# Routing order: identity products, router, slot tables and bias transfers placed differently

**Trace summary.** The page is one execution under the profiler, slowest core; times in us unless marked ns, Lnnn a source line. Parts: engine busy times, 40 slices in busy tenths (PEclk is TensorE's granted clock), DMA queues, the critical chain, the costliest instruction groups (busy, mean ns, idle before and its releaser), DMA issues.

```text
span 1796.9 us, 20846 instructions
## 1 busy us (share of the span) xinstructions
PE 1440.0 (80%) x8548; PEld 865.1 (48%) x8548; DVE 546.2 (30%) x917; ACT 393.7 (22%) x588; POOL 152.4 (8%) x128
## 2 busy tenths in 40 slices
PE   5899978767775767667765776688899999889999
PEld 2884542212221222112211222166799988879997
DVE  3584340000000000000000000058365557635554
ACT  3413310000000000000000000056443336653331
POOL 1830000000000000000000000014400000620000
PEclk7998969687877687787788676799999999899999
DMA  9856539999999999999999999972245544224552
GB/s 378 242 194 232 236 152 417 429 428 429 428 429 428 429 428 429 428 428 429 429 429 428 429 428 428 425 265 94 81 154 187 187 155 149 93 94 154 189 187 103
DMA packets 79811, 542.80 MB, mean 302 GB/s; under 512 B 6547, under 2 KB 9884, under 8 KB 51859
## 3 DMA queue, kind: packets, MB, share of 16 engines
q1 hardware_dynamic: 75888, 535.92, 73.4%
q0 software_dynamic: 2160, 5.84, 1.3%
q10 hardware_dynamic: 1714, 0.36, 0.1%
HBM read 541.01 MB, written 1.08 MB: 302 GB/s over the span
## 4 chain that ended last, share of the span: by engine, by line
DMA 46%; PE 44%; DVE 3%; issue 3%; ACT 2%; POOL 1%; ACTq 1%; DVEq 0%; SPq 0%; POOLq 0%
DMA ring<-in_w_down 22%; DMA ring<-in_w_up 22%; PE bank L1255 9%; PE bank L1256 9%; PE bank L1257 9%; PE bank L1563 3%; PE bank L1580 3%; PE bank L1490 2%; DMA ring<-in_w_in 1%; PE bank L1285 1%; PE bank L1453 1%; PE bank L1432 1%; PE bank L1376 1%; PE bank L1424 1%; POOL big_parts L676 1%
## 5 line engine op out<-in xcount | busy, mean ns | idle before, releaser
L1563 PE MATMUL bank<-ring,low 128*32 128x512 f32 x2016 | 327.5, 797 | 154.9 <-DMA ring<-in_w_up 128.3
L1563 PEld LDWEIGHTS bank<-ring,low 128*32 128x32 f32 x2016 | 67.7, 133 | 397.6 <-DMA ring<-in_w_up 204.2
L1580 PE MATMUL bank<-ring,low 128*32 128x512 f32 x1008 | 177.4, 843 | 94.7 <-DMA ring<-in_w_down 86.0
L1027 ACT ACTIVATE low<-bank 128x512 f32<-128x512 f32 x16 | 9.6, 597 | 856.7 <-PE bank L1563 856.7
L838 ACT ACTIVATE ring_parts<-ring 128x4096 fp32r<-128x4096 f32 (+3 forms) x46 | 151.4, 3299 | 208.1 <-DMA ring<-in_mlp_w_up 94.0
L1870 DVE TENSOR_TENSOR ring_parts<-ring,ring_parts 128x4096 fp32r<-128x4096 f32 (+2 forms) x35 | 148.4, 4244 | 143.7 <-ACT ring_parts L838 143.6
L1255 PE MATMUL bank<-feat_parts,ring_parts 128*128 128x256 f32 x608 | 176.9, 291 | 10.6 <-DVE feat_parts L1938 4.1
L1256 PE MATMUL bank<-feat_parts,ring_parts 128*128 128x256 f32 x640 | 184.8, 289 | 0.0
L1257 PE MATMUL bank<-feat_parts,ring_parts 128*128 128x256 f32 x640 | 184.7, 289 | 0.0
L2207 DVE TENSOR_TENSOR low<-low,bank 128x512 f32<-128x512 f32 x16 | 11.0, 688 | 473.3 <-PE bank L1563 473.3
L1580 PEld LDWEIGHTS bank<-ring,low 128*32 128x32 f32 x1008 | 33.3, 133 | 221.5 <-DMA ring<-in_w_down 142.8
(11 more groups left out here) (350 smaller groups left out, 2005.6 us busy)
## 6 DMA issues: line engine op xcount, KB each, us to landing
ring<-in_w_gate SPq DMA_DIRECT2D x64, 2048.0 KB, 25.8
ring<-in_w_down SPq DMA_DIRECT2D x63, 2048.0 KB, 26.2
ring<-in_w_up SPq DMA_DIRECT2D x62, 2048.0 KB, 23.1
ring<-in_mlp_w_up SPq DMA_DIRECT2D x16, 2048.0 KB, 8.0
ring<-in_mlp_w_down SPq DMA_DIRECT2D x16, 2048.0 KB, 7.8
ring<-in_w_mod SPq DMA_DIRECT2D x12, 2048.0 KB, 15.5
ring<-in_w_in SPq DMA_DIRECT2D x3, 2048.0 KB, 14.1
ring<-in_a_w_in SPq DMA_DIRECT2D x3, 2048.0 KB, 16.2
```

Of the source, the lines that this page charges most:

```text
L1563: last = pe.matmul((GATE if i < 4 else UP)[32 * j:32 * j + 32, :], xsT[:, k, :], held(n, 2)[:, kk, 512 * j:512 * j + 512], start=(k == 0), ...
L1580: last = pe.matmul(TURN[32 * g:32 * g + 32, :], hidT[:, c, 32 * j:32 * j + 32], held(n, 4)[:, c, 512 * d:512 * d + 512], start=(j == 0 and ...
```

**Old kernel.**

| what | value |
|---|---|
| time, median of 3 | 1796.44 us (1796.42 to 1798.3) |
| the profiled execution's own time | 1798.76 us |
| span of its trace | 1796.9 us |
| TensorE busy | 1440.0 us (80%) |
| DMA share, GB/s in 290.5 to 1172 us | 1.01, 428 |
| DMA share, GB/s in 258 to 265 us | 0.01, 2 |
| granted clock in 60 to 83 us | 1.00 |
| granted clock in 83 to 98 us | 0.77 |
| granted clock in 234.8 to 240.8 us | 0.50 |
| granted clock in 240.8 to 245.9 us | 0.99 |
| granted clock in 258 to 265 us | 0.50 |

**Reference program.**

```python
h = modulate(rms_norm(x, norm_mix_g[l]), sh1, sc1)
hc = modulate(rms_norm(ctx, norm_mix_g[l]), csh1, csc1)
u, q, k, v = jnp.split(h @ w_in[l], splits, axis=-1)
k_c, v_c = jnp.split(hc @ w_in[l][:, splits[1]:], 2, axis=-1)
y_conv = conv_mixer(u, conv_w[l], conv_b[l], conv_ln_g[l], conv_ln_b[l])
y_attn = na_attention(q, k, v, k_c, v_c, rpb[l], idx)
x = x + g1 * (jnp.concatenate([y_conv, y_attn], axis=-1) @ w_out[l])
h2 = modulate(rms_norm(x, norm_ffn_g[l]), sh2, sc2)
x = x + g2 * ec_moe(h2, w_router[l], w_gate[l], w_up[l], w_down[l])

def ec_moe(h, w_router, w_gate, w_up, w_down):
    cap = EC_FACTOR * T // N_EXPERTS
    aff = jax.nn.softmax((h @ w_router).astype(jnp.float32), axis=-1)
    wts, tok = lax.top_k(jnp.swapaxes(aff, 1, 2), cap)
    xs = h[bidx, tok]
    hid = jax.nn.silu(jnp.einsum('becd,edf->becf', xs, w_gate)) * jnp.einsum('becd,edf->becf', xs, w_up)
    y = jnp.einsum('becf,efd->becd', hid, w_down) * wts[..., None].astype(h.dtype)
    return jnp.zeros_like(h).at[bidx, tok].add(y)
```

**Modification.** In GpSimd's program the low part of k's weights is made before the first bias transfers, and that of v's before the last sixteen. The modulation product that stood behind the v projection stands behind the first two score groups. The four identity products that bring x into the sums are spread over four places: two between the transposes of the two token tiles, one behind the affinities' transposes, one behind the slot positions. ScalarE evicts `x2T1` and `x2T3`, VectorE `x2T0` and `x2T2`. The router product goes by k outside and token tile inside, and waits for each pair as it is turned. Both slot tables `G` are written before the weighted ones, each with a signal, and expert 0's gather goes by token tile outside and waits for each table.

```diff
--- before.py
+++ after.py
@@ -696,15 +696,14 @@
             pool.wait_ge(sem("w_high"), 1)
             low_a, raw_a, high_a = a_parts(1)
             pool.tensor_tensor(low_a, raw_a, high_a.bitcast(F32), ALU.subtract).then_inc(sem("w_low_in"), 1)
-            for name in "gq":
+            for name in "gqk":
                 weights_low(proj[name])
             pool.wait_ge(chunk_used, proj["g"] + 1)
             bias_rows(0)
             bias_rows(1)
-            weights_low(proj["k"])
+            weights_low(proj["v"])
             bias_rows(2)
             bias_rows(3)
-            weights_low(proj["v"])
 
             pool.wait_ge(*banks.filled("lg"))
             gf = I["norm_final_g"].rearrange("(a d) -> a d", a=1)
@@ -1014,6 +1013,12 @@
 
             warm_root()
             rms("r2", x, xn, D, lambda t: [(sem("x1"), t + 1)])
+            for i in (1, 3):
+                act.wait_ge(*banks.filled(f"x2T{i}"))
+                for k in (2 * i, 2 * i + 1):
+                    last = act.activation(hA[:, k, :], bk(f"x2T{i}")[:, (k % 2) * T:(k % 2 + 1) * T], ACT.Identity,
+                                          bias=B2[:, k:k + 1], scale=A2[:, k:k + 1])
+                last.then_inc(banks.drain_sem(f"x2T{i}"), 1)
 
             act.wait_ge(sem("lg_max"), 1)
             for t in range(NT):
@@ -1218,10 +1223,12 @@
 
                 ins.then_inc(chunk_used if banks.at[name][3] is not None else banks.fill_sem(name), 1)
 
-            def turn_tokens(src, name, n=4, order=ident, ready=None):
+            def turn_tokens(src, name, n=4, order=ident, ready=None, between=None):
 
 
                 for t in range(NT):
+                    if t and between:
+                        between()
                     if ready:
                         pe.wait_ge(sem(ready), t + 1)
                     for i in range(n):
@@ -1348,7 +1355,7 @@
                         token_major_split(f"v{i}", hx[i // 2], split_as(proj["v"], KD, 512), (i % 2) * P, 512)
                 if name == "a":
                     turn_tokens(ctxt, "cT", ready="rc_xn")
-                else:
+                elif name != "v":
                     mod_products(1, "gqkv".index(name))
 
             def mod_broadcast(i):
@@ -1378,6 +1385,7 @@
 
                 score_group(0)
                 score_group(1)
+                mod_products(1, 3)
                 for i in range(N_AT + 1):
                     if i + 2 < N_AT:
                         score_group(i + 2)
@@ -1493,20 +1501,24 @@
                             end(last, name)
 
 
-            turn_tokens(xn, "x2T", ready="r2_xn")
-
-            banks.wait_all_free(pe, "sums", range(4, 8))
-            for t in range(NT):
+            def sum_begin(t, d):
+                banks.wait_all_free(pe, "sums", [4 + 2 * t + d])
+                pe.matmul(SUM[2 * t + d][:, :], ident, x[:, t, 512 * d:512 * d + 512], start=True, stop=False,
+                          skip_group_check=True)
+
+            def first_sums():
                 for d in range(2):
-                    pe.matmul(SUM[2 * t + d][:, :], ident, x[:, t, 512 * d:512 * d + 512], start=True, stop=False,
-                              skip_group_check=True)
-            pe.wait_ge(*drained("x2T3"))
+                    sum_begin(0, d)
+
+            turn_tokens(xn, "x2T", ready="r2_xn", between=first_sums)
             pe.wait_ge(sem("ld_wr"), 16)
             banks.wait_free(pe, "lg")
-            for t in range(NT):
-                for k in range(KD):
+            for k in range(KD):
+                if k % 2 == 0:
+                    pe.wait_ge(*drained(f"x2T{k // 2}"))
+                for t in range(NT):
                     last = pe.matmul(bk("lg")[:, t * N_EXP:(t + 1) * N_EXP], hA[:, k, t * P:(t + 1) * P], wr[:, k, :],
-                                     start=(k == 0), stop=(k == KD - 1))
+                                     start=(k == 0 and t == 0), stop=(k == KD - 1), skip_group_check=True)
             end(last, "lg")
 
             banks.wait_free(pe, "ab2")
@@ -1521,6 +1533,7 @@
             for t in range(NT):
                 last = pe.transpose(bk("affT")[0:N_EXP, t * P:(t + 1) * P], aff[:, t, :], ident)
             end(last, "affT")
+            sum_begin(1, 0)
             pe.wait_ge(sem("chosen"), 1)
             banks.wait_free(pe, "mkT")
             for t in range(NT):
@@ -1533,17 +1546,19 @@
             pe.matmul(bk("pos")[:, 0:N_EXP], tri, mk[:, 0, :], start=True, stop=True)
             pe.matmul(bk("pos")[:, N_EXP:2 * N_EXP], ones, mk[:, 0, :], start=True, stop=False)
             end(pe.matmul(bk("pos")[:, N_EXP:2 * N_EXP], tri, mk[:, 1, :], start=False, stop=True), "pos")
+            sum_begin(1, 1)
 
 
             banks.wait_all_free(pe, "experts", range(4))
-            pe.wait_ge(sem("slots"), 1)
-            def expert(e, first, turn):
-
-                for k in range(KD):
-                    for t in range(NT):
+            def expert(e, first, turn, slots=None):
+
+                for t in range(NT):
+                    if slots:
+                        pe.wait_ge(slots, t + 1)
+                    for k in range(KD):
                         last = pe.matmul(MISC[:, k * CAP:(k + 1) * CAP],
                                          xn[:, t, 2 * P * (k // 2) + k % 2:2 * P * (k // 2 + 1):2],
-                                         G[:, t, bass.ds(e * CAP, CAP)], start=(t == 0), stop=(t == NT - 1),
+                                         G[:, t, bass.ds(e * CAP, CAP)], start=(t == 0 and k == 0), stop=(t == NT - 1),
                                          skip_group_check=True)
                 last.then_inc(sem("ex_gather"), 1)
 
@@ -1589,7 +1604,7 @@
                                          ysb[64 * d:64 * d + 64, :], start=False, stop=False, skip_group_check=True)
                     last.then_inc(sem("ex_sum"), 1)
 
-            expert(0, FIRST_EXP, 0)
+            expert(0, FIRST_EXP, 0, sem("slots"))
             with pe.Fori(1, N_EXP) as e:
                 expert(e, FIRST_EXP + PER_EXP, (e - 1) * (16 * PER_EXP // SLOTS))
 
@@ -2138,7 +2153,7 @@
                         last.then_inc(sem("x1"), 1)
                         dve.wait_ge(sem("x1"), t + 1)
                         normed("r2", xn, x, D, t).then_inc(sem("r2_xn"), 1)
-            for i in range(4):
+            for i in (0, 2):
                 dve.wait_ge(*banks.filled(f"x2T{i}"))
                 for k in (2 * i, 2 * i + 1):
                     last = dve.tensor_scalar(hA[:, k, :], bk(f"x2T{i}")[:, (k % 2) * T:(k % 2 + 1) * T],
@@ -2180,13 +2195,14 @@
             dve.wait_ge(*drained("pos"))
             link(dve.scalar_tensor_tensor(out=posm, in0=posm, scalar=-1.0, in1=mk, op0=ALU.add, op1=ALU.add))
             for t in range(NT):
-                g3 = split(G[:, t, :], N_EXP)
-                link(dve.tensor_tensor(g3, iota.unsqueeze(1).to_broadcast([P, N_EXP, CAP]),
-                                       posm[:, t, :].unsqueeze(2).to_broadcast([P, N_EXP, CAP]), ALU.is_equal))
-                last = dve.tensor_tensor(split(Gw[:, t, :], N_EXP), g3, aff[:, t, :].unsqueeze(2).to_broadcast([P, N_EXP, CAP]),
-                                         ALU.mult)
-            last.then_inc(sem("slots"), 1)
-            dve.wait_ge(sem("slots"), 1)
+                dve.tensor_tensor(split(G[:, t, :], N_EXP), iota.unsqueeze(1).to_broadcast([P, N_EXP, CAP]),
+                                  posm[:, t, :].unsqueeze(2).to_broadcast([P, N_EXP, CAP]), ALU.is_equal).then_inc(sem("slots"), 1)
+            dve.wait_ge(sem("slots"), NT)
+            for t in range(NT):
+                last = dve.tensor_tensor(split(Gw[:, t, :], N_EXP), split(G[:, t, :], N_EXP),
+                                         aff[:, t, :].unsqueeze(2).to_broadcast([P, N_EXP, CAP]), ALU.mult)
+            last.then_inc(sem("weighted"), 1)
+            dve.wait_ge(sem("weighted"), 1)
 
             n0 = link.n
             with dve.Fori(0, N_EXP) as e:
```

**Predicted.** TensorE's order of work was taken as the bound up to the experts, then the expert weights' transfers. Front 7 + routing 4.5 + gather 2.1 = 13.6 us, less a little for clock and semaphores, gave 1783.2 us, range 1779.5 to 1788.5.

**Outcome.** The edit hardly moved the run time (-0.39%).

The changed kernel takes 1789.56 us (median of 6 runs, 1787.78 to 1792.47), the kernel before 1796.52 us (6 runs, 1794.31 to 1798.3): a ratio of 0.9961, with a 95% interval of 0.9948 to 0.9973. That is 7.0 us less, about half of the 13.2 us that were forecast (1796.44 - 1783.2), and above the range of 1779.5 to 1788.5 us. The profiled execution took 1792.47 us, its span is 1790.7 us, 6.2 us less than the span before.

A forecast was written before the change was run, and what follows sets the result against it.

The forecast's parts named there:

- the front: From the input projections to the first softmax: new GpSimd order and moved modulation product together save 7 us.
- new order of GpSimd's work: At the k projection: low part ready before TensorE wants it, saving 3.85 us of wait and 2.3 us of slow products.
- the modulation product: At the start of attention: moved from before the first scores into a wait on the softmax, saving up to 1.9 us.
- the routing: From the x2T transposes to expert 0's gather: 4.5 us up to the router's end and 2.1 us at the gather.
- The k projection's wait: Before the k projection: TensorE's 3.85 us wait goes, and 2.3 us of slow products after it.
- The v subtraction: GpSimd's low part of v's weights, before the v projection: ends near 110 us and just meets TensorE, without a wait.
- The router: After the transposes: ends near 239.5 us instead of 245.8 at the high clock; 4.5 us counted.
- the low-clock case: At the router product: TensorE falls to 0.50, its 3.64 us double, and the gain is only about 3 us.
- The gather: Expert 0's gather starts after the first slot table instead of after four DVE operations, 2.1 us earlier.
- What is saved ahead of the experts moves them all: From expert 0's first product on: time saved earlier moves the whole transfer-bound stretch of expert weights, 290 to 1172 us.

**Why the prediction was wrong.**

The direction was right and the size was not: 13.2 us less were forecast (1783.2 us, range 1779.5 to 1788.5), 7.0 us less were measured (1789.56 us), outside the range. The forecast was 7 us from the front (new order of GpSimd's work 6.2 and the modulation product up to 1.9, rounded down) and 6.6 us from the routing. The largest term failed: the new order of GpSimd's work, counted at 6.2 us, was worth nothing. The main cause of the measured gain is the one term that was taken as small. With the modulation product moved behind the first two score groups, and nothing else changed, the kernel took 1787.15 us against 1795.52, 8.4 us less (ratio 0.9953, 0.9939 to 0.9966); with the routing part alone 1791.58 against 1795.04, and with GpSimd's new order alone 1796.52 against 1795.52. So the direction came right in part by something that the forecast did not count: the granted clock at the start of attention.

**The k projection's wait** (3.85 us and 2.3 us of slow products) went as forecast: k's low part ended at 85.0, TensorE went on at once, and the granted clock was 1.00 in 83 to 98 us instead of 0.77.

**The v subtraction** was said to end "near 110" and to "just meet TensorE". This step failed. It ended at 117.6, in an execution that ran 2.0 us late there, and TensorE waited 5.5 us and then worked some 3 us at the low clock. "Near 110" is where it had ended before (110.15), when v's weights had landed earlier, though the change moved the first sixteen bias transfers from between 70 and 80 us to between 85 and 95, right onto the start of those weights. Before, the second sixteen had begun 5.4 us after them (0.77 MB and 29.0% of the DMA engines' time in 83.2 to 97.4 us). The weights took 19.7 us to land instead of 14.1; with the bias transfers held back they took 7.9. In 85.3 to 105.1 us of the changed kernel the bias transfers moved 1.05 MB and took 43.4% of the DMA engines' time, the weights and the modulation chunk 3.10 MB and 52.0%. The Trainium skill ("DMA: Bandwidth & Descriptors", Queues, rings and completion order) says that each DMA engine takes turns between the queues that have work for it, a packet at a time. The trace agrees in that the chunk of 2 MB and the bias rows were under way together and the chunk slowed down; the turns themselves no run here shows. So the order of GpSimd's work was worth nothing (ratio 1.0007, 0.9998 to 1.0016) where 6.2 us were counted. That alone would take the forecast from 1783.2 us to 1789.4. That this is the measured time is chance, because the next two steps missed as well, in opposite directions.

**The modulation product** was counted at no more than its own length of 1.9 us. This step failed too, in the other direction. The wait that it now fills had left TensorE busy for 2.77 us of 142 to 147, and the granted clock then was 0.50 in 147 to 152 and 0.78 in 152 to 160. With the wait filled it was 1.00 throughout, in the changed kernel and in the one with this move alone; where another wait of 6.1 us came back at this place, with the bias transfers held for v's weights, it was 0.50 in 142 to 147 again. The way from the projections to the first transposes of the routing became 5.35 us shorter by this move alone, and kernels with the same code on this way differ by up to 1.3 us. The other 3.0 of its 8.4 us came in the routing, whose code it leaves as it was, and are not shown to come from the move. The forecast did price the clock after the wait before k, and left it out here. The Trainium skill ("TensorE: Matmul & The Clock Gate", What's actually happening) says that the clock is set by how busy the engine has been recently; the traces of this stretch agree. The two misses partly cancelled: for this whole way 7 us were counted and 4.85 came.

**The router** was to end 6.3 us earlier at the high clock and about 3 at the low one, and 4.5 were counted. From the first transpose to the router's end it took 12.90 us instead of 15.29, 2.4 less: the low-clock case came true, and that term was too large by 2.1 us. After pauses of 1.55 and 0.53 us the 32 products took 6.98 us instead of 3.64, and 6.98, 6.02 and 6.02 in three more kernels with the same pauses. With all four identity products in the longer pause they took 3.72, and the stretch 9.65. The forecast named this case, but gave it only part of the weight. It also compared with one trace of before in which the clock was low under the identity products. The old routing code needed 15.29, 13.70 and 12.31 us in three kernels, the new one 11.95 to 12.91 in four, so what the rearrangement itself saves there lies anywhere between 3.3 us and a loss of 0.6. In all three with the old code the router's products took 3.64 us: there the identity products kept TensorE busy while the other engines evicted the transposes. So their new place is a gain only as far as it doesn't cost the clock.

**The gather** was to start 2.1 us earlier. The stretch from the router's end to expert 0's first product shrank from 20.21 to 18.53 us, and to 18.4 to 18.5 in every kernel with the new slot tables: 1.7 to 1.9 us. This step was right but for 0.2 to 0.4 us.

**What is saved ahead of the experts moves them all**: the traces agree with it. 8.9 us were saved between the g projection and expert 0's first product, and from there to the end the changed kernel took 0.7 us more, where eight kernels differ by 5.0 us.

What stays open: by medians the parts give 8.4 + 3.5 - 1.0 = 10.9 us, together they measured 7.0. The intervals are too wide to tell whether that is a real difference: by them the modulation product is worth 6.1 to 11.0 us, the routing part 4.8 us to a loss of 0.5, GpSimd's order 0.4 to a loss of 2.9, and the whole change 4.9 to 9.3. If it is real, one reason is argued and not shown: each of the parts may save time where the routing ran at the low clock in the trace of before, and that can be saved only once. Why the clock was high under the same routing code in one execution and low in another, whether by the earlier part of the kernel or by chance, was not settled; for each kernel only one execution was profiled.

**What to carry to other kernels.**

Work put into an engine's wait may be worth more than its length: with TensorE, look at the granted clock of the stretch behind the wait, and price the products there at both levels. Taking work out of the path can cost the clock in the same way: with the identity products moved away from the evictions the router's products took 6.02 to 6.98 us in four kernels, against 3.64 in the three that kept them there.

Before a transfer is moved in time, list what else will be landing at its new place and who waits for that. Here a wait went from k to v, and with v's weights protected from there to the mask addition; only an order in which all three land in time could have paid, and no run here had one.

**What the runs showed of the hardware.**

The bias transfers are no light load: sixteen of 64 KB, 1.05 MB in 512 packets, more than doubled the landing time of a chunk of 2 MB (7.9 to 19.7 us). A single wait of TensorE of 2.1 us ahead of 144.2 us was followed by a granted clock of 0.50 in 147 to 152 us. A pause of 1.55 us, with one of 0.53 us behind it, was enough for the clock to fall to 0.50 for the router's 6.98 us, and for it to be low under the router in all four kernels that have these pauses; without the longer one the clock held for 3.72 us of router, and the pause of 0.53 us alone did no harm. But the length of a pause does not settle it: after the old routing code's pause of 3.27 us the identity products took 5.75, 4.15 and 3.60 us in three kernels, and in the last of them the clock was 1.00 in 232 to 237 us, right behind the pause. And the part of the kernel behind expert 0's first product, nearly the same code in all eight kernels, took between 1526.6 and 1531.6 us, a spread as wide as most of the differences measured here.
